# Closing two projections tile by tile, with the attention half of one beside the recurrence

## What was changed

The slabs of the output projection and of `down.3` are ordered by depth, so all column halves' first depth comes first. The attention half of `mix.0` (`pe_rows_open`) becomes part of the filling beside the recurrence's last stages; that of `mix.1` follows before TensorE waits for the recurrence. `pe_rows_close` then ends the banks tile by tile, with the transposes of tiles 0 and 1 between the matmuls, into banks of tiles already read. After the output projection ScalarE squares both halves out of PSUM, and VectorE multiplies by the gain out of PSUM, where there was a copy to `f_rows`, a square of it and a product on GpSimd. ScalarE's and VectorE's steps follow written orders (`in_order`). The zeroes come from a tile of their own, in 30 pieces of 512 KB, one after each of the following slab loads; the gain row, the slab after the rings' next and the residual rows are loaded without waiting for them. The same diff, cut to its core:

```diff
-    for hf in range(2):
-        deep(f"out.{hf}.", w["w_out"][0], 0, D, 512 * hf)
+    def by_depth(name, a, r0):
+        for n in range(2):
+            for hf in range(2):
+                deep(f"{name}{hf}.", a, r0 + 512 * n, 512, 512 * hf, first=n)
+    by_depth("out.", w["w_out"][0], 0)
...
+        elif down == 3:
+            by_depth("down.3.", w["w_ffn_down"][0], 3 * D)
...
+        def plan_rows(unit, hf, first, last, read, hold=False):
+            for t in range(NT):
+                banks.plan(f"{unit}.{hf}/{t}", read(t), hold=hold)
+            inner_slabs[0] += 1
+            slab_end[slab_no[first]] = (slab_used, inner_slabs[0])
+            slab_end[slab_no[last]] = banks.full_at(f"{unit}.{hf}/{NT - 1}")
+        def pe_row(pe, name, unit, t, k0, opens, acts=None):
+            xh, xl = acts or (ahi, alo)
+            n = slab_no[name]
+            k, c = slab_shape(n)
+            if t == 0:
+                pe.wait_ge(lo_made, n + 1)
+            wh, wl = view(whi, n % SPLIT, k, c), view(wlo, n % SPLIT, k, c)
+            acc = banks.open(pe, f"{unit}/{t}") if opens else banks.banks[banks.at[f"{unit}/{t}"][0]]
+            ts = slice(t * P, (t + 1) * P)
+            ins = three_passes(acc[:, :], [((xh[:, k0 + i, ts], xl[:, k0 + i, ts]), (wh[:, i, :], wl[:, i, :])) for i in range(k)],
+                               opens, not opens)
+            if not opens:
+                banks.filled(ins, f"{unit}/{t}")
+            elif t == NT - 1:
+                ins.then_inc(slab_used, 1)
+        def pe_rows_open(pe, name, unit, **how):
+            for t in range(NT):
+                pe_row(pe, name, unit, t, 0, True, **how)
+                yield
+        def pe_rows_close(pe, names, units, turn, **how):
+            for t, hf in ((0, 0), (1, 0), (0, 1), (1, 1), (2, 0), (2, 1), (3, 0), (3, 1)):
+                pe_row(pe, names[hf], units[hf], t, 4, False, **how)
+                if (t, hf) in ((2, 1), (3, 0)):
+                    next(turn)
+            in_turn(turn)
...
             yield from rounds(TURN_ROUNDS, later(2, turn_units("attn1", NT, KH)))
+            plan_rows("mix", 0, "out.0.0", "out.0.1", lambda t: (mix_out, 2 * t + 1), hold=True)
+            yield from range(NT)
...
-        FILL_LAST = [0, 6, 6, 0, 3, 1, 1, 1, 1, 1, 1] + [1] * INVERT_PARTS + [2, 2, 2, 2, 2, 2, 2, 2, 3, 1, 2, 2, 2]
+        FILL_LAST = [0, 6, 6, 0, 3, 1, 1, 1, 1, 1, 1] + [1] * INVERT_PARTS + [2, 2, 2, 2, 2, 2, 2, 3, 3, 3, 3, 2, 2]
...
+            yield from pe_rows_open(pe, "out.0.0", "mix.0")
...
-            nc.gpsimd.memset(gain_row[:, :], 0.0).then_inc(zeros_made, 1)
             make_lo(pool, pool_slab, slab_no["rv1"] + 1 + SPLIT)
...
-                sp.dma_start(kt[:, j, :], qk_dram[KH + j]).then_inc(qk_back[j], 16)
+                sp.dma_start(qt[:, j, :], qk_dram[j]).then_inc(qk_back[j > 0], 16)
+                sp.dma_start(kt[:, j, :], qk_dram[KH + j]).then_inc(qk_back[j > 0], 16)
                 if j == 0:
                     for t in range(NT):
                         sp.dma_start(vt[t // 2][:, t % 2, :], v_dram[t]).then_inc(v_back, 16)
-            load_slabs(sp, sp_slab, slab_no["out.1.0"] + 1)
-            sp.wait_ge(zeros_made, 1)
-            sp.dma_start(slots_dram.rearrange("(t p) d -> p t d", p=P),
-                         gain_row[:, :].unsqueeze(1).broadcast_to([P, MOE_TILES, D])).then_inc(slots_zeroed, 16)
-            sp.dma_start(y_dram[NE * P:, :].rearrange("(t p) d -> p t d", p=P),
-                         gain_row[:, :].unsqueeze(1).broadcast_to([P, EXTRA, D])).then_inc(slots_zeroed, 16)
+            load_slabs(sp, sp_slab, slab_no["rv1"] + 2 + RAW)
...
         def sp_phase2(sp):
+            sp.wait_ge(rows_normed, turns["attn1"]["tile"] + NT)
+            load_gain(sp, "norm_mix_post")
             load_slabs(sp, sp_slab, slab_no["out.1.1"] + 1)
             wait_pairs(sp)
             load_gain(sp, "norm_ffn_pre")
             x_view = w["x"][0].rearrange("(t p) d -> p t d", p=P)
             for t in range(NT):
                 sp.dma_start(x[:, t, :], x_view[:, t, :]).then_inc(x_in[t], 16)
-            sp.wait_ge(slots_zeroed, 32)
-            load_gain(sp, "norm_mix_post")
             load_slabs(sp, sp_slab, slab_no["up.0.0"] + RAW)
             sp.wait_ge(x_added, NT)
             load_gain(sp, "norm_ffn_post")
-            load_slabs(sp, sp_slab, slab_no["down.0.0.0"] + RAW)
+            load_slabs(sp, sp_slab, slab_no["up.0.1"] + RAW)
             sp.wait_ge(rows_normed, turns["ffn"]["tile"] + NT)
             load_gain(sp, "norm_mix_g_2")
+            sp.wait_ge(zeros_made, 1)
+            for i in range(MOE_TILES + EXTRA):
+                load_slabs(sp, sp_slab, min(sp_slab[0] + 1, slab_no["glu_gate0"] + RAW))
+                to = slots_dram[i * P:(i + 1) * P, :] if i < MOE_TILES else y_dram[(i - EXTRA) * P:(i - EXTRA + 1) * P, :]
+                sp.dma_start(to, zeros[:, :]).then_inc(slots_zeroed, 16)
...
         def pe_phase2(pe):
+            in_turn(pe_rows_open(pe, "out.1.0", "mix.1"))
             wait_pairs(pe)
-            for hf in range(2):
-                pe_deep(pe, [f"out.{hf}.0", f"out.{hf}.1"], f"mix.{hf}")
-            in_turn(pe_turn(pe, "ffn", normal2_of))
+            pe_rows_close(pe, ["out.0.1", "out.1.1"], ["mix.0", "mix.1"], pe_turn(pe, "ffn", normal2_of))
             columns_ready(pe, "ffn")
             for up, down in FFN_ORDER:
                 if up is not None:
                     for s in range(4):
                         pe_wide(pe, f"up.{up}.{s}")
+                    continue
+                pe.wait_ge(up_lo, 8 * down + 8)
+                acts = fhi[:, down % 2, :, :], flo[:, down % 2, :, :]
+                if down < 3:
+                    for hf in range(2):
+                        pe_deep(pe, [f"down.{down}.{hf}.0", f"down.{down}.{hf}.1"], f"down.{down}.{hf}", acts=acts)
                 else:
-                    pe.wait_ge(up_lo, 8 * down + 8)
-                    b = down % 2
                     for hf in range(2):
-                        pe_deep(pe, [f"down.{down}.{hf}.0", f"down.{down}.{hf}.1"], f"down.{down}.{hf}",
...
+                        in_turn(pe_rows_open(pe, f"down.3.{hf}.0", f"down.3.{hf}", acts=acts))
+                    pe_rows_close(pe, ["down.3.0.1", "down.3.1.1"], ["down.3.0", "down.3.1"],
+                                  pe_turn(pe, "mix2", normal3_of), acts=acts)
...
+        def act_mixed(act):
+            for t in range(NT):
+                if t >= 2:
+                    act.wait_ge(post_sq, 3 * (t - 1))
+                for hf in range(2):
+                    acc = banks.take(act, f"mix.{hf}/{t}")
+                    nc.scalar.activation(post_scratch[:, t % 2, hf * 512:(hf + 1) * 512], acc[:, :], ACT.Square,
+                                         accum_out=psums[:, 4 * hf + t:4 * hf + t + 1]).then_inc(post_sq, 1)
+                act.wait_ge(post_sq, 3 * t + 2)
+                nc.scalar.activation(psums[:, 12 + t:13 + t], psums[:, 4 + t:5 + t], ACT.Identity, scale=1.0 / D,
+                                     bias=const("eps")[:, 0:1]).then_inc(post_sq, 1)
+                act.wait_ge(post_sq, 3 * t + 3)
+                nc.scalar.activation(psums[:, 4 + t:5 + t], psums[:, t:t + 1], ACT.Sqrt, scale=1.0 / D,
+                                     bias=psums[:, 12 + t:13 + t]).then_inc(post_root, 1)
                 yield
...
-                dve.wait_ge(post_gained, n)
+                if stage:
+                    dve.wait_ge(post_gained, t + 1)
+                else:
+                    dve.wait_ge(mix_out, 2 * t + 2)
                 nc.vector.scalar_tensor_tensor(out=x[:, t, :], in0=gained[:, t, :], scalar=psums[:, 8 + t:9 + t], in1=x[:, t, :],
                                                op0=ALU.mult, op1=ALU.add).then_inc(x_added, 1)
...
         def act_phase2(act):
-            make_hi(act, act_slab, slab_no["up.0.0"] + 1)
-            in_turn(act_post(act, 0, 4), later(2, act_norm(act, "ffn", lambda t: x[:, t, :], x_ready_after(1), scratch2, sums2)),
-                    later(4, act_split(act, "ffn", ahi)))
+            make_hi(act, act_slab, slab_no["out.1.1"] + 1)
+            in_order("post post norm norm post split norm split post slab split norm split",
+                     post=act_mixed(act), norm=act_norm(act, "ffn", lambda t: x[:, t, :], x_ready_after(1), scratch2, sums2),
+                     split=act_split(act, "ffn", ahi), slab=act_slab_after(act, slab_no["up.0.0"] + 1))
             for up, down in FFN_ORDER:
                 if up is not None:
                     for s in range(4):
...
                             act.wait_ge(up_sq, n + 1)
                             nc.scalar.activation(fhi[:, up % 2, m, :], relu2[:, n % 2, :], ACT.Copy).then_inc(up_hi, 1)
                 else:
-                    make_hi(act, act_slab, slab_no[f"down.{down}.1.1"] + 1 + SPLIT - (down == 3))
-            in_turn(act_post(act, 1, 8 + 24 + 4),
```

(161 more changed lines are left out.)

15 lines of the change are left out of this document (7 added, 8 removed).

## The computation

```python
attn = _rms_norm(_dilated_attention(q, k, v), attn_out_gain[i])      # 512 wide
rw = _rwkv7(r_r, k_r, v_r, xw, xa, xg, ...)                          # 512 wide, the recurrence
mixed = jnp.concatenate([attn, rw], axis=-1) @ w_out[i]              # 1024 x 1024
x = x + _rms_norm(mixed, norm_mix_post[i])
h = _rms_norm(x, norm_ffn_pre[i])
f = jnp.square(jax.nn.relu(h @ w_ffn_up[i])) @ w_ffn_down[i]         # 4096 wide inside
x = x + _rms_norm(f, norm_ffn_post[i])
...
# second block
h = rmsnorm(x, norm_mix_g[l])
proj = h @ w_in[l]
```

## Where the time went without the edit

| | before |
|---|---|
| median of 3 runs | 1706.33 us (1704.08 to 1707.39) |
| profiled execution, its own time | 1707.13 us |
| its span | 1705.3 us |
| mean granted TensorE clock | 0.906 |
| TensorE busy | 1499.0 us (88%) |
| VectorE, ScalarE, GpSimd busy | 711.7, 522.3, 513.0 us |
| residual pass on VectorE (L1744), 128 x 1024, four tiles of the first hole | 3.25, 2.59, 1.29, 1.28 us |
| gain product on GpSimd (L1751), 128 x 1024, four tiles | 11.27 us |
| high part of a slab (ScalarE, L405), low part (GpSimd, L413) | 1.92, 4.6 us |

### Its profile

One profiled execution on the slowest core, in us unless ns is written; L12 is line 12 of the kernel. 1 busy time (PEld: TensorE's weight loads), 2 busy tenths in 40 slices (PEclk: granted clock), 3 DMA queues, 4 the chain that ended last, 5 costly groups with the idle time before them and its releaser, 6 DMA issues.

```text
span 1705.3 us, 17431 instructions
## 1 busy us (share of the span) xinstructions
PE 1499.0 (88%) x6888; PEld 1134.5 (67%) x6888; DVE 711.7 (42%) x1140; ACT 522.3 (31%) x852; POOL 513.0 (30%) x207
## 2 busy tenths in 40 slices
PE   6998997699769999999979999699999886699991
PEld 5876876477557888888858777465778765344440
DVE  3449267833344533333151990334252164111213
ACT  4433245233233322223142225333333452001111
POOL 2353022000344655546443432321334400100002
PEclk9999698557778999999979999799999996799996
DMA  5233002000843333232213322110123406599944
GB/s 193 82 110 112 25 25 99 1 1 1 350 168 111 104 99 93 90 96 98 99 51 98 111 87 63 49 50 26 50 99 137 137 1 261 201 371 368 368 156 161
DMA packets 97491, 204.76 MB, mean 120 GB/s; under 512 B 6240, under 2 KB 55648, under 8 KB 90752
## 3 DMA queue, kind: packets, MB, share of 16 engines
q1 hardware_dynamic: 90064, 176.87, 30.1%
q0 software_dynamic: 7344, 26.74, 4.0%
HBM read 169.52 MB, written 34.08 MB: 119 GB/s over the span
## 4 chain that ended last, share of the span: by engine, by line
PE 76%; DVE 9%; issue 5%; ACT 3%; DMA 3%; POOL 3%; SPq 1%; DVEq 0%; POOLq 0%; ACTq 0%
PE bank L476 16%; PE bank L477 16%; PE bank L478 16%; PE bank L2480 7%; PE bank L2500 4%; PE bank L682 3%; PE bank L701 2%; DVE rw_work L1412 2%; PE bank L692 2%; DMA raw<-in_w_out_dram 2%; PE bank L1080 2%; PE bank L684 1%; DVE rw_beta L1410 1%; POOL wlo L413 1%; SPq L1629 1%
## 5 line engine op out<-in xcount | busy, mean ns | idle before, releaser
L413 POOL TENSOR_TENSOR wlo<-raw,whi 128x2048 fp32r<-128x2048 f32 (+1 forms) x84 | 382.7, 4557 | 626.7 <-ACT whi L405 626.7
L476 PE MATMUL bank<-alo,whi 128*128 128x512 f32 (+1 forms) x728 | 290.6, 399 | 13.9 <-POOL wlo L413 5.2
L478 PE MATMUL bank<-ahi,wlo 128*128 128x512 f32 (+1 forms) x728 | 286.3, 393 | 0.0
L477 PE MATMUL bank<-ahi,whi 128*128 128x512 f32 (+1 forms) x728 | 286.3, 393 | 0.0
L405 ACT ACTIVATE whi<-raw 128x2048 fp32r<-128x2048 f32 (+1 forms) x84 | 159.1, 1894 | 347.1 <-PE bank L478 322.4
L476 PEld LDWEIGHTS bank<-alo,whi 128*128 128x128 f32 (+1 forms) x728 | 138.5, 190 | 47.3 <-issue 7.5
L478 PEld LDWEIGHTS bank<-ahi,wlo 128*128 128x128 f32 (+1 forms) x728 | 138.2, 190 | 29.6
L477 PEld LDWEIGHTS bank<-ahi,whi 128*128 128x128 f32 (+1 forms) x728 | 138.4, 190 | 29.1 <-issue 0.7
L1789 DVE TENSOR_TENSOR ffn_relu<-ffn_relu 128x512 f32<-128x512 f32 x32 | 97.7, 3053 | 106.5 <-ACT ffn_relu L1768 106.5
L2480 PE MATMUL bank<-expert_gate_up,expert_x_t 128*128 128x512 f32 x272 | 121.6, 600 | 4.4 <-DVE expert_x_t L2653 4.4
L476 PE MATMUL bank<-wlo,ffn_hi 128*128 128x512 f32 x256 | 99.6, 389 | 0.0
(11 more groups left out here) (386 smaller groups left out, 2349.1 us busy)
## 6 DMA issues: line engine op xcount, KB each, us to landing
raw<-in_w_in_dram SPq DMA_DIRECT2D x18, 1024.0 KB, 5.3
expert_gate_up<-in_expert_w_gate_dram SPq DMA_DIRECT2D x17, 1024.0 KB, 8.3
expert_gate_up<-in_expert_w_up_dram SPq DMA_DIRECT2D x17, 1024.0 KB, 10.5
expert_down<-in_expert_w_down_dram SPq DMA_DIRECT2D x17, 1024.0 KB, 5.5
raw<-in_w_ffn_up_dram SPq DMA_DIRECT2D x16, 1024.0 KB, 5.8
raw<-in_w_ffn_down_dram SPq DMA_DIRECT2D x16, 1024.0 KB, 5.0
raw<-in_w_in_first_dram SPq DMA_DIRECT2D x12, 1024.0 KB, 5.5
expert_rows_dram<-gain_row SPq DMA_DIRECT2D x1, 11776.0 KB, 31.1
```

The costliest lines, as they stand in the source:

```text
L413: nc.gpsimd.tensor_tensor(wlo[:, n % SPLIT, 0:k * c], raw[:, n % RAW, 0:k * c], whi[:, n % SPLIT, 0:k * c].bitcast(F32), ALU.subtract).the ...
L476: nc.tensor.matmul(acc, sh, ml, start=first and i == 0, stop=False)
L477: nc.tensor.matmul(acc, sh, mh, start=False, stop=False)
L478: ins = nc.tensor.matmul(acc, sl, mh, start=False, stop=last and end)
```

## Timing with the edit

About level: a run takes 0.4% less time than it did.

The changed kernel takes 1698.25 us (median of 16 runs, 1694.15 to 1704.54), against 1706.51 us for the kernel before (1703.13 to 1709.29). The ratio is 0.996, with a 95% interval of 0.9948 to 0.9972: faster by 0.4% (8.3 us by the medians), where 1.1% (18 us) was forecast. The profiled execution took 1704.34 us (span 1702.4 us), so it is one of the longer ones.

What follows compares the result with a forecast made beforehand. TensorE was taken as the limit except in two holes, where the change acts; 16 us from the first and 2.5 us from the second, zeroes nothing, made 18 us in all: 1688 us, between 1680 and 1698 us.

Steps and rivals of the forecast that it cites:

- the first half: Changes from the recurrence's end to the up projection: 9 us from filled idle time plus 7 us of tail, 16 us.
- the second half: Changes from the last down projection to the second block's first matmul: 2.5 us net gain.
- two sums: Gains at TensorE's two idle stretches, before the up projection and before the second block: 16 us and 2.5 us.
- first hole: TensorE's idle time from the recurrence's end to the up projection; 16 us to be won there.
- second hole: TensorE idle from 869.75 to 888.22 us, 18.5 us: 3 us cost, tail shrinks to about 13, 2.5 us net.
- Filling TensorE's idle time, less the costs: Before the up projection: attention half's matmuls fill 11.9 us idle, against transposes (about 2) and slab wait (about 1): 9 net.
- The tail gave 9.8 us: Before the up projection: only the last tile's own chain stays, some 11.5 us where 18.4 were: 7 us.
- The zeroes: They leave the stretch before the up projection; in 30 pieces beside the feed-forward loads they cost nothing, TensorE staying busy.
- the later stages keep their length: Stages after the changed places start as much earlier as was won and last as long as before.
- The rival: In-order TensorE queue delays the recurrence's end beyond what it fills, tails stay long: 1708 us; within 0.2% had 0.04.

Runs made afterwards that it cites:

- the two repairs: Changed kernel with GpSimd making the second block's first low part early, 1690.45 us; the same with VectorE's written order at the last down projection changed too, 1689.3 us.

## Looking back

### Why the forecast gain was halved

**The main cause: the last down projection, closed tile by tile, got slower.** It was forecast to win 2.5 us, and cost 8.1 us of the trace, up projection to second block 378.3 us where it was 370.2. With that part alone put back as before and all else changed, the kernel took 1683.99 us, 22.5 us below before and 14.3 below the changed kernel. So the first half, forecast at 16 us, brought 19.3 us at the start of the second block in that run, and the second half took back more than half of the time won. The forecast's two sums were 16 and 2.5 us. The first hole gave 3.1 us more, the second 10.6 less (8.1 lost instead of 2.5 won), which leaves the 11.0 us of the profile at the second block; the medians are 8.3 apart.

**The step that failed** was the sum of the second hole: 3 us of cost among the matmuls and a tail that was to shrink from 18.5 to 13 us, with the engines beside TensorE taken as free.

- The matmuls grew by 6.1 us (from 350.2 to 356.3 us), not 3. The transposes (0.85 us for each of two tiles) and the slab wait (1.28 us) were sized rightly. Missing were 2.5 us in which TensorE stood, 1.93 and 0.56, because the transposes of tiles 0 and 1 are queued ahead of tile 3's matmuls and the norms were not ready. The first residual took 3.45 us, where others take 1.28, beside GpSimd's gain product of the next tile, which ended 1.1 us before it. The last 0.6 us wasn't traced to one place.
- The tail grew by 2 us (from 20.0 to 22.0). The forecast followed tile 3's own chain and took the engines for free. But VectorE's written order reads tile 3 5.3 us after it was closed, and the low part of the next slab, which was made ahead of the tail before, now stands behind a memset that waits for all columns: 4.8 us. 22.0 less these two is 11.9 us, so the chain alone was sized well. They can't simply be taken off, though: with the low part made early the stretch fell by 2.7 us only, as the norm of tile 3 took 3.42 us beside it instead of 1.28. With VectorE's order changed too it fell by a further 1.7 (about 2.3 against a repeat of the changed kernel whose TensorE slowed to 1.2 GHz for the same few matmuls), as two other passes took 3.41 and 4.17 us beside GpSimd.

**The first hole was right in mechanism, and a little too small.** Forecast were 16 us, measured 19.1. Filling TensorE's idle time, less the costs, gave 9.3 us (the last matmul ends at 486.6 instead of 495.9) where 9 were forecast. The tail gave 9.8 us where 7 were: the forecast measured the old tail from the last eviction, 499.56 us, as if that started when the matmuls ended. They had ended at 495.9; VectorE had waited 2.44 us for GpSimd's gain product and then stood in a residual pass of 3.25 us. The old tail was 22.1 us, the new one is 12.3, against some 11.5 forecast; the norm of tile 3 took 3.11 us in it, where the forecast left 1.3 or 3.2 open and added up 1.3. The same misreading hid 1.5 us of the old second tail.

**The zeroes.** They were rightly taken as part of the first hole and as free later: moved alone, with the gain row loaded early, they brought the up projection forward by 5.4 us, and the feed-forward stage was 0.2 us longer. How the other 13.7 us divide between the filled idle time and the order by tiles was argued from the trace and not run.

**That the later stages keep their length** held in some executions and not in others. The 11.0 us won at the start of the second block were 2.9 us at the end of the profiled execution, a 1704 us run, and the medians differ by 8.3. In that execution the granted clock was 1.2 GHz for 30.7 us around and behind the idle time ahead of the second block's attention, where the kernel before showed 17.1 us, and 6.4 us were lost between 1073 and 1093 us of the old time. A repeat of the same kernel at 1694.28 us, with 17.1 us at 1.2 GHz there, did not lose them: 10.8 us ahead of before at the second block, it was 12.9 ahead at the end. A second repeat, at 1696.97 us and with 23.9 us, was 10.9 ahead and 10.1 at the end. Why one kernel is granted the full clock sooner in one execution than in another stays open. 7 of 16 runs lie at 1703 us or above, near enough to the one profiled to be taken for the same event, though only that one was seen in detail. With the second half put back the sign was the other way: 19.3 us ahead at the second block, 23.6 us in the end.

**The rival** in the forecast, a recurrence pushed back by the queued matmuls, did happen in part: the last gated rows come 9.8 us later (ScalarE's high part of them starts at 450.78 us instead of 440.96). It cost nothing that the trace shows: TensorE was busy with the output projection's attention rows meanwhile, and waited only 1.27 us before the last matmuls, for a slab.

### What to carry to other kernels

Closing a product tile by tile paid here where the limiting engine had stood idle before; where it was busy to the last matmul, all that it could win was the tail, and each wait for a transpose queued too early (1.93 and 0.56 us) was lost at once. Size such a tail with the queues of all engines written out, what stands ahead of the last tile in each and what was moved behind a late wait, and not by one tile's chain. Measure each half of such a change alone: here the first half alone was worth 22.5 us, and the second took 14.3 of it back.

### What the runs showed of the hardware

- A VectorE pass with two SBUF inputs stood until a GpSimd pass was over: 1.28 us alone, and 3.45, 3.42, 3.41 and 4.17 us with GpSimd passes that ended 1.1 us before them in each case. The last three of these decided what the two repairs were worth.
- One kernel on one chip type had times of 1694 to 1704 us in 16 runs. At the start of the second block's attention TensorE stands idle for 11.1 us and, a few small products later, for 5.2. The granted clock was 1.2 GHz there for 17.1, 23.9 and 30.7 us in three profiles of the changed kernel, with the same work and the same idle times ahead of it; from the first matmul behind the 5.2 us on, that left 3.2, 9.6 and 17.8 us at 1.2 GHz. A change of 8 us in such a kernel is read from landmarks in the trace before it is read from its times.
